# Conformer convolutions issued in pairs on TensorE, with refitted cost estimates in the placement

**Trace summary.** How to read it: one execution, slowest core, us unless ns; L and a number is a source line. 1 busy time by engine, 2 the same in 40 slices (tenths; PEclk the granted TensorE clock), 3 DMA queues, 4 the chain that set the end, 5 groups by cost and what they waited for, 6 DMA issues and landing times.

```text
span 789.4 us, 16350 instructions; the slowest of 8 cores (787.3 to 789.4 us)
## 1 busy us (share of the span) xinstructions
PE 767.9 (97%) x5215; PEld 408.5 (52%) x5269; DVE 484.1 (61%) x769; ACT 380.0 (48%) x631; POOL 306.6 (39%) x379
## 2 busy tenths in 40 slices
PE   8899999999999999999999999999999999999994
PEld 7556666654444444445555566666444444444441
DVE  1322268986656577455655657975665654887467
ACT  1222367555545584354454478546433447635421
POOL 4121148864011146346111016945501113783393
PEclk9999999999999999999999999999999999999998
DMA  8877889987987864654797895994646677342022
GB/s 123 162 152 144 177 136 167 149 129 176 212 209 188 186 138 62 94 70 82 129 213 179 180 216 103 154 174 72 133 112 178 159 194 187 54 67 28 1 99 115
DMA packets 77060, 108.59 MB, mean 138 GB/s; under 512 B 24496, under 2 KB 46000, under 8 KB 76464
## 3 DMA queue, kind: packets, MB, share of 16 engines
q0 software_dynamic: 28944, 61.22, 46.5%
q1 hardware_dynamic: 48032, 46.31, 22.2%
HBM read 116.78 MB, written 16.78 MB: 169 GB/s over the span
## 4 chain that ended last, share of the span: by engine, by line
PE 92%; issue 3%; DMA 2%; DVE 2%; POOL 0%; ACT 0%; DVEq 0%; ACTq 0%; POOLq 0%
PE ps L556 60%; PE ps L1135 20%; PE ps L709 8%; DMA xT<-xint 2%; PE ps L753 1%; PE ps L739 1%; PE ps L948 1%; DVE mem L591 1%; DVE xT L591 1%; DVE mem L928 0%; DVE mem L586 0%; PE ps L537 0%; ACT mem L582 0%; POOL wrg L497 0%; PE ps L1058 0%
## 5 line engine op out<-in xcount | busy, mean ns | idle before, releaser
L556 PE MATMUL ps<-xT,wrg 128*128 128x512 bf16 (+7 forms) x2790 | 515.4, 339 | 3.7 <-issue 1.4
L556 PEld LDWEIGHTS ps<-xT,wrg 128*128 128x128 bf16 x2816 | 272.1, 98 | 229.7 <-issue 13.7
L582 ACT ACTIVATE mem<-ps 128x512 f32<-128x512 f32 (+12 forms) x284 | 131.3, 484 | 181.1 <-PE ps L556 140.4
L586 POOL TENSOR_TENSOR yb<-mem 128x512 bf16<-128x512 f32 (+3 forms) x120 | 129.0, 1081 | 130.4 <-ACT mem L582 57.8
L1135 PE MATMUL ps<-wo,yb 128*128 128x512 bf16 x743 | 174.7, 379 | 1.1
L497 POOL DMA_DIRECT2D wrg<-w_in_r x144 | 80.4, 561 | 204.0 <-PE ps L556 131.2
L582 ACT ACT_TABLE_LOAD x72 | 92.4, 1283 | 62.8 <-DVE mv L1173 46.5
L1135 PEld LDWEIGHTS ps<-wo,yb 128*128 128x128 bf16 x768 | 75.0, 98 | 86.3 <-issue 0.7
L582 ACT ACTIVATE mem<-mem,par 128x384 f32<-128x384 f32 (+3 forms) x80 | 57.4, 727 | 70.1 <-DVE mem L586 62.2
L591 DVE SCALAR_TENSOR_TENSOR Rb<-Rb,ps 128x512 f32<-128x512 f32 (+1 forms) x59 | 40.2, 681 | 73.2 <-PE ps L1135 72.3
L591 DVE SCALAR_TENSOR_TENSOR mem<-mem,par 128x384 f32<-128x384 f32 (+3 forms) x80 | 66.0, 826 | 14.5 <-ACT mem L582 10.1
(11 more groups left out here) (70 smaller groups left out, 383.4 us busy)
## 6 DMA issues: line engine op xcount, KB each, us to landing
wrg<-w_in_r POOLq DMA_DIRECT2D x144, 256.0 KB, 5.5
mem<-mem SPq DMA_DIRECT2D x64, 135.0 KB, 3.2
Rb<-xin SPq DMA_DIRECT2D x16, 512.0 KB, 5.1
x1s<-Rb POOLq DMA_DIRECT2D x16, 512.0 KB, 4.5
Rb<-x1s SPq DMA_DIRECT2D x13, 512.0 KB, 5.0
mem<-mem SPq DMA_DIRECT2D x64, 103.0 KB, 4.9
wo<-w_out_r POOLq DMA_DIRECT2D x24, 256.0 KB, 9.0
out<-Rb POOLq DMA_DIRECT2D x8, 512.0 KB, 3.3
```

Of the source, the lines that this page charges most:

```text
L556: o = P.add("pe", lambda e, kk=kk: e.matmul(bk.ap[:, 0:N], lhsT=wrg_t[:, s, kk, :], rhs=xT(kk, tok0, N), start=(kk == 0), stop=(kk == 7)), ...
L582: return P.add("act", lambda e: e.activation(out=out, in_=in_, func=func, **kw), reads=reads, writes=writes, cost=cost).fin
L586: return P.add(eng, lambda e: e.tensor_tensor(out=out, in0=in0, in1=in1, op=op), reads=reads, writes=writes, cost=0.15 + n * (0.0022 if en ...
```

**Old kernel.**

- median of 3 runs: 790.82 us
- the profiled execution: 790.98 us
- its span, slowest core (all cores 787.3 to 789.4): 789.4 us
- TensorE busy (matmul): 767.9 us, 97%
- TensorE weight loads, beside the matmuls: 408.5 us, 52%
- VectorE / ScalarE / GpSimd busy: 61% / 48% / 39%
- granted TensorE clock, mean of the core: 0.995
- convolution matmuls (line 709): 1280 in 40 convolutions

**Reference program.**

```python
def hybrid_layer(x, w_in, ...):
    h = jnp.einsum("btd,de->bte", x, w_in)                        # (B, T, 4608)
    a_bg, a_cg, a_v, a_z, b_v, b_g, b_z, c_u, c_z = jnp.split(h, splits, axis=-1)   # 512 columns each
    # mixer A: short gated convolution
    y_a = a_bg * causal_depthwise_conv(a_cg * a_v, conv_a_w, conv_a_b)              # width 3
    y_a = y_a * jax.nn.silu(a_z)
    # mixer B: GLU -> depthwise conv (31) -> channel LayerNorm -> swish
    u_b = b_v * jax.nn.sigmoid(b_g)
    u_b = causal_depthwise_conv(u_b, conv_b_w, conv_b_b)
    u_b = jax.nn.silu(layer_norm(u_b, ln_b_g, ln_b_b))
    y_b = u_b * jax.nn.silu(b_z)
    # mixer C: causal means over 2, 4, 8, 16 tokens minus the token, a 128x128 map per group
    p = multiscale_causal_pool(c_u)
    p = jnp.einsum("btgc,gcd->btgd", p, pool_w) + pool_b
    y_c = p.reshape(bsz, t, 512) * pool_scale * jax.nn.silu(c_z)
    out = jnp.einsum("bte,ed->btd", jnp.concatenate([y_a, y_b, y_c], axis=-1), w_out)
    return layer_norm(ALPHA * x + out, ln_g, ln_b)
```

**Modification.** The convolutions of a unit are numbered n = group x tiles + tile. An even one no longer enters TensorE's order by itself: it deposits its matmuls and waits. The odd one that follows takes two PSUM banks and emits both, 64 matmuls in a row. In units with two tiles the two convolutions of the last group (g = 3) stay single. The U buffer of an even one is given back when the pair is emitted. Besides, the event model's costs are raised: ScalarE with a bias, copies, memsets, two kinds of VectorE operation, and the first and last matmul of a convolution.

```diff
--- before.py
+++ after.py
@@ -571,6 +571,8 @@
             for d in out.shape[1:]:
                 n *= d
             cost = 0.17 + 0.00084 * n if psum else 0.2 + 0.00105 * n
+            if bias is not None and n > 1:
+                cost += 0.08 + (0.08 if scale is not None else 0.0)
             table = {AF.Sqrt: "sqrt", AF.Silu: "silu", AF.Tanh: "silu"}.get(func)
             if table is not None and tables["now"] != table:
                 tables["now"] = table
@@ -581,21 +583,21 @@
                 kw["bias"] = bias
             return P.add("act", lambda e: e.activation(out=out, in_=in_, func=func, **kw), reads=reads, writes=writes, cost=cost).fin
 
-        def tt(eng, out, in0, in1, op, reads, writes, psum=False):
+        def tt(eng, out, in0, in1, op, reads, writes, psum=False, more=0.0):
             n = out.shape[-1]
             return P.add(eng, lambda e: e.tensor_tensor(out=out, in0=in0, in1=in1, op=op), reads=reads, writes=writes,
-                         cost=0.15 + n * (0.0022 if eng == "pool" else 0.00106), port=not psum).fin
-
-        def stt(out, in0, scalar, in1, op0, op1, reads, writes, psum=False):
+                         cost=0.15 + n * ((0.0022 if eng == "pool" else 0.00106) + more), port=not psum).fin
+
+        def stt(out, in0, scalar, in1, op0, op1, reads, writes, psum=False, more=0.0):
             n = out.shape[-1]
             return P.add("dve", lambda e: e.scalar_tensor_tensor(out=out, in0=in0, scalar=scalar, in1=in1, op0=op0, op1=op1),
-                         reads=reads, writes=writes, cost=0.15 + n * 0.00106, port=not psum).fin
+                         reads=reads, writes=writes, cost=0.15 + n * (0.00106 + more), port=not psum).fin
 
         def copy(eng, out, in_, reads, writes):
-            return P.add(eng, lambda e: e.tensor_copy(out=out, in_=in_), reads=reads, writes=writes, cost=0.25, port=True).fin
+            return P.add(eng, lambda e: e.tensor_copy(out=out, in_=in_), reads=reads, writes=writes, cost=0.4, port=True).fin
 
         def zero(eng, out, writes):
-            P.add(eng, lambda e: e.memset(out, 0.0), writes=writes, cost=0.1)
+            P.add(eng, lambda e: e.memset(out, 0.0), writes=writes, cost=0.25)
 
         def pcol(li, g, c):
             return par_t[:, li, g, c:c + 1]
@@ -699,21 +701,46 @@
             spawn(fz, gz())
             p2fill()
 
+        first = {}
+
         def conv(u, g, t, off, N, d, Ub, Uv, last):
             li, blk = UNITS[u]
             q = 4 * u + g
             yield lambda: diags[0] > q
-            Pc = yield from new_bank()
-            for j in range(8):
-                for s4 in range(4):
-                    o = P.add("pe", lambda e, j=j, s4=s4: e.matmul(
-                        Pc.ap[32 * s4:32 * s4 + 32, 0:N], lhsT=Lm_t[:, q % 2, s4, j, :], rhs=Uv[:, s4, d + 4 * j:d + 4 * j + N],
-                        start=(j == 0), stop=(j == 7), tile_position=(0, 32 * s4)),
-                        reads=[R_Lm[q % 2], Ub.res[s4]], writes=Pc.res if (j, s4) in ((0, 0), (7, 3)) else [], cost=mmc(N) / 4)
-            Ub.free()
+            job = {}
+
+            def emit():
+                Pc = job["bank"]
+                for j in range(8):
+                    for s4 in range(4):
+                        o = P.add("pe", lambda e, j=j, s4=s4: e.matmul(
+                            Pc.ap[32 * s4:32 * s4 + 32, 0:N], lhsT=Lm_t[:, q % 2, s4, j, :], rhs=Uv[:, s4, d + 4 * j:d + 4 * j + N],
+                            start=(j == 0), stop=(j == 7), tile_position=(0, 32 * s4)),
+                            reads=[R_Lm[q % 2], Ub.res[s4]], writes=Pc.res if (j, s4) in ((0, 0), (7, 3)) else [],
+                            cost=mmc(N) / 4 + (0.1 if (j, s4) in ((0, 0), (7, 3)) else 0.0))
+                Ub.free()
+                job["fin"] = o.fin
+
+            nt = len(unit_tiles(li, blk))
+            n = g * nt + t
+            alone = nt == 2 and g == 3
+            if n % 2 == 0 and not alone:
+                first[u, n] = job, emit
+                yield lambda: "fin" in job
+            else:
+                if not alone:
+                    yield lambda: (u, n - 1) in first
+                    pj, pe = first.pop((u, n - 1))
+                    pj["bank"] = yield from new_bank()
+                    job["bank"] = yield from new_bank()
+                    pe()
+                else:
+                    job["bank"] = yield from new_bank()
+                emit()
+            Pc, fin = job["bank"], job["fin"]
             if last:
-                spawn(o.fin + 1.0, call(lambda: emit_diag(q + 2)))
-            yield o.fin
+                spawn(fin + 1.0, call(lambda: emit_diag(q + 2)))
+            yield fin
             cb = yield from take(Z_CB + (g * TBH + off) * 2, BF16, N)
             f = act(cb.ap, Pc.ap[:, 0:N], AF.Identity, Pc.res + [R_par[li]], cb.res, scale=0.5, bias=pcol(li, g, 4), psum=True)
             Pc.free()
@@ -793,7 +820,7 @@
 
         def gate(u, g, t, off, N, X, rs, sz, left):
             li, blk = UNITS[u]
-            f = tt("dve", X.ap, X.ap, rs.ap, ALU.mult, X.res + rs.res, X.res)
+            f = tt("dve", X.ap, X.ap, rs.ap, ALU.mult, X.res + rs.res, X.res, more=0.0006)
             left[0] -= 1
             if left[0] == 0:
                 rs.free()
@@ -846,7 +873,7 @@
                 f = act(cA.ap, ua.ap[:, d:d + N], AF.Identity, ua.res + [R_par[li]], cA.res, scale=pcol(li, g, 0), bias=pcol(li, g, 3))
                 yield f
                 for k in (1, 2):
-                    f = stt(cA.ap, ua.ap[:, d + k:d + k + N], pcol(li, g, k), cA.ap, ALU.mult, ALU.add, ua.res + [R_par[li]] + cA.res, cA.res)
+                    f = stt(cA.ap, ua.ap[:, d + k:d + k + N], pcol(li, g, k), cA.ap, ALU.mult, ALU.add, ua.res + [R_par[li]] + cA.res, cA.res, more=0.0004)
                 ua.free()
                 S["cA"] = cA
 
```

**After the run.** Run time stayed within half a per cent, down by 0.49%.

787.05 us, median of 5 runs (786.45 to 787.88), against 790.82 us: 3.8 us less, ratio 0.9951 with a 95% interval of 0.9936 to 0.9965.

A forecast was written before the change was run, and what follows sets the result against it. The prediction took TensorE to bound the kernel wherever the change acts. Eighteen fewer exits and entries at 0.21 us give 3.8 us less, nothing counted for the new estimates: 787.1 us expected, range 785.3 to 789.9 us.

The forecast's parts named there:

- The main cause: At TensorE's entries to and exits from convolution strips: 0.21 us each, 18 fewer with 22 stretches for 40, 3.8 us saved.
- TensorE is the bound where the change acts: In stages with convolutions: TensorE, busy 97% of the span, waits for almost nothing; largest single waits there about 1 us.
- Buffers and banks held until a pair is complete would stall units 0 and 2: GLU of units 0 and 2 waits for a buffer, half a microsecond at 12 pairs: about 793 us; slower: chance 0.09.
- The refitted estimates were counted as nothing, with a microsecond of scatter: New estimates move instructions on engines with idle time: counted as nothing, about a microsecond of scatter either way.

**Why the prediction was right.**

**The main cause: TensorE loses about 0.21 us each time it goes from full 128x128 matmuls into the 128x32 column strips of a Conformer convolution and back; with two convolutions in a row it does so 22 times in place of 40.** In the kernel before, a convolution of 512 columns took 1.84 us in the chain where eight rounds at the full matmuls' pace are 1.73, and the eight full matmuls behind it 1.83 where others take 1.73. In the changed kernel a pair takes 3.57 us, not twice 1.84, and the 1.83 us behind it comes once. 18 fewer times 0.21 us is 3.8 us; 3.8 us were measured (790.82 to 787.05 us, ratio 0.9951, 0.9936 to 0.9965). The cause is the one forecast; that 787.05 us met the 787.1 forecast to a tenth is luck in part, as the interval goes from 2.8 to 5.1 us and two waits that the sum did not hold, one gone and one new, nearly cancel (below).

What makes this more than a fitting sum: one full matmul of 128 columns put between the convolutions of each pair brought the time back above that of the kernel before (ratio 1.0015), while the same matmul ahead of each pair left most of the gain (0.9963). The order on every other engine was the same in both, so what differs is going out of the strips and back in, 4.1 us by these ratios for 18 pairs. In the chain that was 3.84 us against 3.63 for one pair.

**TensorE is the bound where the change acts: held.** On the slowest core of the changed kernel TensorE waits 6 us for other engines and DMAs in a span of 785, 4.6 of them in the first 27 us, and the convolutions wait for nothing. So time saved on TensorE came off the end nearly one for one.

**Buffers and banks held until a pair is complete would stall units 0 and 2, for a time of about 793 us: did not happen.** The feared half microsecond at each of 12 pairs would show as waits of TensorE in units 0 and 2; the changed kernel's waits name no convolution, and its pairs in unit 0 follow the full matmuls without a gap.

**The refitted estimates were counted as nothing, with a microsecond of scatter: about right in size, and not neutral.** With the refit alone the kernel took 1.1 us more (ratio 1.0014, 1.0004 to 1.0023). Every core then waits 1.1 us at the halo's statistics matmul, a wait that neither the kernel before nor the pairing alone has, and no longer the 0.6 us or more that every core of those two waits at the matmul of mixer C's map. On top of the pairing the refit does not show as a loss: both together gave 0.9951 and the pairing alone 0.9960, with intervals that overlap (0.9936 to 0.9965, 0.9946 to 0.9974). The changed kernel has made the same exchange: 0.9 us at the halo's statistics matmul, nothing from another engine at mixer C's map. Whether the refit helps by some tenths once the convolutions are paired stays open.

**What the price is made of.** The trace shows where it stands: the weight loads, which otherwise run ahead beside the matmuls, stand still for 0.3 to 0.4 us where a convolution begins (40 times before, 22 times after, none inside a pair) and again behind it. The standing still marks the place and is not the price: on the way back into the strips behind one short full matmul of 128 columns the weight loads show hardly a gap (0.07 us), and the convolution still took 1.84 us in place of 1.73. A weight load takes 0.097 us, close to the 0.10 to 0.11 us lost at each change. That the loss is that load's time, laid bare, is argued from the sizes and not tried. The Trainium skill, "TensorEngine Tiling (Array Packing)", Key Properties, says that changing the tiling mode, and not merely the tile, drains TensorE; this case's traces agree in so far as they show a price at each such change and none within one mode: 0.11 us on the way in and 0.10 on the way out, and nothing between two convolutions that use the same strips.

**What to carry to other kernels.**

On a kernel bound by TensorE, read in the chain what a stretch of small-tile matmuls and the full matmuls behind it take against the plain pace; the excess, times the stretches that can be merged, is the gain, here 0.21 us times 18. Merge them only if the later result has slack and the buffers that are held last: here three or four buffers for `U` and eight banks were enough, and no convolution waited. Refitted costs in a scheduler are a change of order like any other and are to be timed alone; alone they brought one wait of 1.1 us here and took away one of 0.6 to 0.7.

**What the runs showed of the hardware.**

The full matmul behind the strips paid its share though it was short: the added one of 128 columns took 0.06 us in the chain between full matmuls and strips, and 0.16 us directly behind strips. Its weight load shows it as well: the gap before it came at all 18 places when it stood between two convolutions, and at none when it stood ahead of the pair. These are the waits of weight loads with the added matmuls between:

```profile
PEld ps L716 <- issue: 8.7, 23, 0.4
PEld ps L736 <- issue: 6.0, 18, 0.4
```

Line 716 enters the strips 40 times in this kernel, and only 23 gaps are listed (22 on the other seven cores): directly behind the added matmul hardly any time lies between the loads (0.07 us below). Around one of them, as a timeline of weight loads (the gap in brackets):

```profile
201.32 0.10 PEld L736 LDWEIGHTS ps<-ones 128*128 128x128 bf16 x1 [0.42 <-issue]
201.49 1.42 PEld L716 LDWEIGHTS ps<-mem,Lm 128*32 128x32 bf16 x32
```

The convolution there took 1.84 us all the same, so the length of the gap does not tell the price.
